# First FFN output: block products for the second and third pair of output tiles

### What does this kernel compute?

```python
def swiglu(u, w_in, w_out):          # w_in (1024, 2 x 2816), w_out (2816, 1024), float32
    a, b = split(u @ w_in)
    return (silu(a) * b) @ w_out
h = swiglu(modulate(x, 0), p['w_ffn1_in'], p['w_ffn1_out'])
x = layer_norm(ALPHA * x + 0.5 * gate[:, 0] * h, p['ln_gain'][0], p['ln_bias'][0])
```

### What does the change do?

The first pair of output tiles and the last keep their products. The second and third pair take their first eight K tiles as a 2 by 2 block product (two output tiles by two groups of four K tiles, two token halves) made of seven block products of 12 matmuls. For this, sums of the FFN's hidden values are made and split while the first pair is multiplied, and sums of weight blocks in each of the two pairs. A third buffer of raw weights (RX) lies behind the factors. The loop over pairs is written out on every engine. The diff, cut to its core:

```diff
+        over_f = ExitStack()
+        FR = sb("FR", [P, 8 * HK * HT], F32R, over_f)
+        over_f.close()
+        over_f2 = ExitStack()
+        FRF = sb("FRF", [P, 8 * HK * HT], F32, over_f2)
+        over_f2.close()
...
-            with pe.Fori(0, KT // 2 - 1) as it:
-                out_body(it)
+            out_body(0)
+            for p in (1, 2):
+                out_seven_pe(pe, p)
...
-            with act.Fori(0, KT // 2 - 1) as it:
-                for j in range(6):
-                    hi(act, *split_args(b, j + 1, it, 6))
+            for j in range(5):
+                if j == 3:
+                    out_factor_hi(act, 0)
+                    out_factor_hi(act, 1)
+                hi(act, *split_args(b, j + 1, 0, 6))
+            out_factor_hi(act, 2)
+            out_factor_hi(act, 3)
+            for p in (1, 2):
+                out_seven_act(act, p)
+            act.sem_inc(st_silu, 2 * OUTP)
+            hi(act, *split_args(b, 0, 3, 6))
...
-            with dve.Fori(0, KT // 2 - 1) as it:
-                out_body(it, lambda j: split_args(b, j + 1, it, 6))
-            nc.vector.drain()
+            for j in range(5):
+                lo(dve, *split_args(b, j + 1, 0, 6)[:2])
+                if j < 2:
+                    out_whole(j)
+                elif j == 2:
+                    out_factor_sum(dve, 0)
+                    dve.wait_ge(xsp, SEVEN[0].x0 + 2 * 16 * KT)
+                    residual(dve, 0, 0, 0, CH0[b] + (2 + 3))
+                    out_factor_sum(dve, 1)
+                elif j == 3:
+                    out_factor_sum(dve, 2)
+                    out_factor_sum(dve, 3)
+                    out_factor_lo(dve, 0)
+                else:
+                    out_factor_lo(dve, 1)
+                    out_factor_lo(dve, 2)
+            out_pair_begin(dve, 1)
+            out_odd_tile(dve, 0)
+            out_seven_dve(dve, 1)
+            out_pair_begin(dve, 2)
+            out_odd_tile(dve, 1)
+            out_seven_dve(dve, 2)
+            lo(dve, *split_args(b, 0, 3, 6)[:2])
+            out_odd_tile(dve, 2)
+            nc.vector.drain()
+            out_token_sum(2, 1)
+            nc.vector.drain()
+            dve.sem_inc(st_h, OUTP)
+            dve.sem_inc(st_h2, OUTP)
...
-            sp.wait_ge(chunk_mm, 2 + CH0[b])
+            sp.wait_ge(chunk_mm, 3 + CH0[b])
+            for p in (1, 2):
+                for j in range(6):
+                    n, slot, _full = split_args(b, j, p, 6)
+                    h, c = OUT_ORDER[j]
+                    k0, nk = sum(OUTK[:c]), OUTK[c]
+                    buf = RX if j == 2 else RAW[:, slot, :]
+                    source = w2v[:, k0:k0 + nk, (2 * p + h) * P:(2 * p + h + 1) * P]
+                    if j == 2:
+                        sp.wait_ge(raw_full[slot], split_args(b, 0, p, 6)[2])
+                        if p == 2:
+                            sp.wait_ge(split_done, CH0[b] + 6 + 2 + 3)
+                        sp.dma_start(buf[:, 0:nk * P].rearrange("p (k n) -> p k n", k=nk), source).then_inc(raw_full[slot], 16)
+                    else:
+                        load_chunk(sp, n, slot, [(buf[:, 0:nk * P].rearrange("p (k n) -> p k n", k=nk), source)])
...
+        OUT_ORDER = ((0, 0), (1, 0), (0, 1), (0, 2), (1, 1), (1, 2))
+        RX = AR2[:, 8 * HK * HT - WCH:AR2N]
+        OA, OU = T2[:, 0, LOW], T2[:, 0, HIGH]
+        OP = T2[:, 1, 2 * P:2 * P + HT]
+        OXS = MU[:, 0:BLK]
...
+        def out_whole(q):
+            nc.vector.tensor_tensor(out_region(FRF, q), HH[:, q * HK:(q + 1) * HK, :].bitcast(F32),
+                                    HL[:, q * HK:(q + 1) * HK, :].bitcast(F32), ALU.add)
+            nc.vector.drain()
+        def out_factor_sum(dve, n):
+            r1, r2 = out_region(FRF, 0), out_region(FRF, 1)
+            t1, t3, t2, t4 = (out_sum(FRF, q) for q in range(4))
+            out, x, y, op = ((t1, r1[:, :, HIGH], r1[:, :, LOW], ALU.subtract), (t3, r2[:, :, HIGH], r1[:, :, HIGH], ALU.subtract),
+                             (t2, t3, r1[:, :, LOW], ALU.add), (t4, r2[:, :, LOW], t2, ALU.subtract))[n]
+            if n >= 2:
+                dve.wait_ge(tf_made, 4 + n)
+            nc.vector.tensor_tensor(out, x, y, op).then_inc(tf_made, 1)
...
+        def out_factor_hi(act, n):
+            act.wait_ge(tf_made, 4 + max(2, n + 1))
+            nc.scalar.activation(out_factor_high(n), out_sum(FRF, n), ACT.Copy).then_inc(tb_hi, 1)
+        def out_factor_lo(dve, n):
+            dve.wait_ge(tb_hi, 4 + n + 1)
+            nc.vector.tensor_tensor(out_sum(FR, n), out_sum(FRF, n), out_factor_high(n).bitcast(F32),
+                                    ALU.subtract).then_inc(tb_split, 1)
...
+            ring = ((a, 0), (a, 1), (b, 0), (b, 1), (a, 0), (b, 0), (b, 1))
+            return (ra[:, 0], OXS, OXS, ra[:, 1], rb[:, 0], ra[:, 1], rb[:, 1]), ring, ra, rb
...
+            moving = ((HH[:, 0:HK, LOW], HL[:, 0:HK, LOW]), (out_factor_high(0), out_sum(FR, 0)),
+                      (out_factor_high(2), out_sum(FR, 2)), (HH[:, HK:KT, LOW], HL[:, HK:KT, LOW]),
+                      (out_factor_high(1), out_sum(FR, 1)), (HH[:, HK:KT, HIGH], HL[:, HK:KT, HIGH]),
+                      (out_factor_high(3), out_sum(FR, 3)))
...
+            for i, bank in enumerate((ba, bc, ba, bb, ba, bc, ba)):
+                if i < 5:
+                    pe.wait_ge(st_split, m + (7 if i == 4 else i + 1))
+                else:
+                    pe.wait_ge(split_done, n + i - 5 + 3)
+                if p == 1 and i in (1, 2, 6):
+                    pe.wait_ge(tb_split, 4 + (1, 3, 0, 0, 0, 4)[i - 1])
+                if i == 0:
+                    pe.wait_ge(slot_free[0], SL0[b][0] + 1 + p)
+                elif i == 2:
+                    pe.wait_ge(st_copy, 3 * q + 1)
+                elif i == 3:
+                    pe.wait_ge(slot_free[1], SL0[b][1] + 1 + p)
+                elif i == 4:
+                    pe.wait_ge(st_copy, 3 * q + 3)
+                elif i == 6:
+                    pe.wait_ge(st_sum, 3 * q + 1)
+                rh, rl = moving[i]
...
+        def out_seven_act(act, p):
+            q, m, n = out_base(p)
+            ba, bb, bc, bd = out_banks(p)
+            for i in range(4):
+                out_block_hi(act, p, i)
+            act.wait_ge(st_mm, m + 1)
+            nc.scalar.activation(OA, acc(ba), ACT.Copy).then_inc(st_copy, 1)
+            out_block_hi(act, p, 4)
+            act.wait_ge(st_mm, m + 2)
+            act.wait_ge(slot_free[1], SL0["ffn1_out"][1] + 1 + p)
+            nc.scalar.activation(OP, acc(bc), ACT.Copy).then_inc(st_copy, 1)
+            act.wait_ge(st_mm, m + 3)
+            nc.scalar.activation(OU, acc(ba), ACT.Copy).then_inc(st_copy, 1)
+            out_block_hi(act, p, 5)
+            out_block_hi(act, p, 6)
+            for j in range(2, 6):
+                nn, slot, full = split_args("ffn1_out", j, p, 6)
+                if j == 2:
+                    act.wait_ge(raw_full[slot], full)
+                    act.wait_ge(chunk_mm, nn + 1)
+                    nc.scalar.activation(WH[:, slot, 0:OUTK[1] * P], RX[:, 0:OUTK[1] * P], ACT.Copy).then_inc(hi_done, 1)
+                else:
+                    hi(act, nn, slot, full)
...
+        def out_pair_begin(dve, p):
+            q, m, n = out_base(p)
+            _blk, _ring, ra, rb = out_blocks()
+            slots = [(CH0["ffn1_out"] + j) % 2 for j in range(2)]
+            dve.wait_ge(raw_full[slots[1]], split_args("ffn1_out", 1, p, 6)[2])
+            if p > 1:
+                dve.wait_ge(st_s24, 2 * q)
+            nc.vector.tensor_tensor(OXS, rb[:, 0], rb[:, 1], ALU.add).then_inc(st_s13, 1)
+            out_block_lo(dve, p, 0)
+            dve.wait_ge(st_s13, 2 * q + 1)
+            nc.vector.tensor_tensor(rb[:, 0], ra[:, 0], rb[:, 0], ALU.subtract).then_inc(st_s13, 1)
+            out_block_lo(dve, p, 1)
+            dve.wait_ge(st_split, m + 2)
+            nc.vector.tensor_tensor(OXS, OXS, ra[:, 0], ALU.subtract).then_inc(st_s24, 1)
+            if p == 1:
+                out_factor_lo(dve, 3)
...
+        def out_odd_tile(dve, p):
+            q, m, n = out_base(p)
+            ba, bb, bc, bd = out_banks(p) if p else (2, 0, 0, 3)
+            dve.wait_ge(chunk_mm, n + 5 + 3)
+            if p:
+                nc.vector.tensor_tensor(OP, OP, acc(bd), ALU.add)
+                nc.vector.drain()
+            out_gated(2 * p + 1, acc(ba), OP if p else acc(bd), OU, OP)
+            nc.vector.drain()
+            for part, src in ((LOW, OU), (HIGH, OP)):
+                x = XT[:, 2 * p + 1, part]
+                last = nc.vector.scalar_tensor_tensor(out=x, in0=x, scalar=ALPHA, in1=src, op0=ALU.mult, op1=ALU.add)
+            last.then_inc(slot_free[1], 1)
...
+        def out_seven_dve(dve, p):
+            q, m, n = out_base(p)
+            _blk, _ring, ra, rb = out_blocks()
+            ba, bb, bc, bd = out_banks(p)
+            out_block_lo(dve, p, 2)
+            out_block_lo(dve, p, 3)
```

(155 more changed lines are left out.)

### Where does the old version spend its time?

How to read it: one execution, slowest core, us unless ns; L and a number is a source line. 1 busy time by engine, 2 the same in 40 slices (tenths; PEclk the granted TensorE clock), 3 DMA queues, 4 the chain that set the end, 5 groups by cost and what they waited for, 6 DMA issues and landing times.

```text
span 1256.1 us, 25111 instructions
## 1 busy us (share of the span) xinstructions
PE 1214.4 (97%) x9240; PEld 1081.9 (86%) x9240; DVE 828.1 (66%) x1514; ACT 585.7 (47%) x1051; POOL 193.3 (15%) x379
## 2 busy tenths in 40 slices
PE   5999999999999999999989998999999999999997
PEld 3899999999999999996556667989999999978775
DVE  2787778776433375242588866598888888733466
ACT  2365555555211144353466655246555565523443
POOL 3000000000000037642291060041000000140000
PEclk9999999999999989999999999989999999999999
DMA  9935555555722255668251074633333333384564
GB/s 289 286 105 182 156 180 162 175 168 161 239 85 80 79 132 116 156 167 250 65 133 54 2 215 124 200 99 97 93 101 101 92 90 89 114 281 130 166 185 126
DMA packets 222258, 179.85 MB, mean 143 GB/s; under 512 B 48200, under 2 KB 199544, under 8 KB 222089
## 3 DMA queue, kind: packets, MB, share of 16 engines
q1 hardware_dynamic: 215265, 160.28, 43.5%
q0 software_dynamic: 6896, 18.35, 4.9%
HBM read 169.47 MB, written 13.35 MB: 146 GB/s over the span
## 4 chain that ended last, share of the span: by engine, by line
PE 87%; DVE 6%; ACT 3%; DMA 2%; issue 1%; DVEq 1%; SPq 0%; ACTq 0%
PE ps L1488 34%; PE ps L366 21%; PE ps L1089 9%; PE ps L325 3%; PE ps L3012 2%; PE ps L1659 2%; PE ps L2176 1%; PE ps L3000 1%; PE ps L2193 1%; PE ps L308 1%; DMA AW<-in_w_ffn_out_dram 1%; PE ps L1711 1%; PE ps L2285 1%; PE ps L2166 1%; DMA AR<-in_x_sample_dram 1%
## 5 line engine op out<-in xcount | busy, mean ns | idle before, releaser
L1488 PE MATMUL ps<-UH,WH 128*128 128x288 f32 x640 | 190.5, 298 | 1.3 <-DVE RS L1586 1.3
L1488 PE MATMUL ps<-UH,WL 128*128 128x288 f32 x640 | 188.7, 295 | 0.0
L1488 PE MATMUL ps<-UL,WH 128*128 128x288 f32 x640 | 188.4, 294 | 0.0
L1488 PE MATMUL ps<-TB,WH 128*128 128x288 f32 x800 | 161.7, 294 | 0.0
L1436 DVE TENSOR_TENSOR WL<-RAW,WH 128x512 fp32r<-128x512 f32 x160 | 110.0, 687 | 34.6 <-ACT WH L1431 34.5
L1488 PEld LDWEIGHTS ps<-TB,WH 128*128 128x128 f32 x800 | 128.3, 187 | 0.0
L1488 PEld LDWEIGHTS ps<-UH,WH 128*128 128x128 f32 x640 | 120.1, 188 | 8.0 <-DVE T L1573 3.7
L285 DVE TENSOR_TENSOR WL<-RAW,WH 128x1024 fp32r<-128x1024 f32 x52 | 65.2, 1256 | 83.7 <-ACT WH L281 81.8
L1488 PEld LDWEIGHTS ps<-UL,WH 128*128 128x128 f32 x640 | 120.2, 188 | 0.0
L1488 PEld LDWEIGHTS ps<-UH,WL 128*128 128x128 f32 x640 | 120.1, 188 | 0.0
L281 ACT ACTIVATE WH<-RAW 128x1024 fp32r<-128x1024 f32 x53 | 55.9, 1057 | 137.7 <-PE ps L366 126.3
(11 more groups left out here) (465 smaller groups left out, 2675.7 us busy)
## 6 DMA issues: line engine op xcount, KB each, us to landing
AW<-in_w_ada_dram SPq DMA_DIRECT2D x42, 512.0 KB, 4.5
RAW<-in_w_ffn_in_dram SPq DMA_DIRECT2D x80, 256.0 KB, 2.9
RAW<-in_w_ffn_out_dram SPq DMA_DIRECT2D x36, 512.0 KB, 3.8
RAW<-in_w_ffn_in_dram SPq DMA_DIRECT2D x28, 512.0 KB, 3.9
AR<-in_w_ada_dram SPq DMA_DIRECT2D x7, 1024.0 KB, 11.8
RAW<-in_w_ffn_out_dram SPq DMA_DIRECT2D x16, 448.0 KB, 3.7
AR<-in_w_ada_dram SPq DMA_DIRECT2D x14, 512.0 KB, 6.4
RAW<-in_w_in_dram SPq DMA_DIRECT2D x28, 256.0 KB, 4.2
```

What stands on the lines that cost most here:

```text
L1488: mm = nc.tensor.matmul(acc(bank), W[g % 4][:, k * P:(k + 1) * P], R[:, k, :], start=(k == 0 and z == 0 and i in (0, 1, 3)), stop=(k == HK ...
```

### How long did it take before?

| | us |
|---|---|
| median of 3 runs | 1254.68 |
| lowest and highest | 1253.42, 1255.3 |
| the profiled execution's own time | 1257.72 |
| its span | 1256.1 |
| TensorE (PE) busy in it | 1214.4 (97%) |
| VectorE (DVE) busy | 828.1 (66%) |
| ScalarE (ACT) busy | 585.7 (47%) |

### Did it help?

Run time stayed within half a per cent, up by 0.20%.

| | before | with the change |
|---|---|---|
| median of 20 runs each, us | 1254.16 | 1257.05 |
| lowest and highest | 1251.72, 1258.26 | 1252.88, 1260.22 |
| profiled execution, its own time | 1257.72 | 1255.8 |
| its span | 1256.1 | 1254.2 |
| TensorE busy in it | 1214.4 | 1210.7 |

The ratio to the kernel before is 1.0020, interval 1.0011 to 1.0029: by this ratio the change costs about 2.5 us (1.4 to 3.6); the two medians differ by 2.9. The two profiled executions mislead: that of before is among its slower ones and that of after is faster than its median, so their spans must not be compared. The stage can be compared: from the start of ScalarE's copy that chunk 0 sets free (323.83 us before, 325.21 after) to TensorE's first wait in the layer norm behind the stage (matmul at 462.03 and at 464.11) it takes 138.20 us before and 138.90 after, 0.7 us more.

The account below looks back on a forecast made before the run. The prediction took TensorE to bound the stage and summed -3.2 (matmuls saved) + 2.4 + 2.1 + 0.3 (stalls) = +1.6 us, from 1254.7 to 1256.3 us. The range was 1253.6 to 1259.0 us.

Parts of the forecast that it names:

- The saving: Second and third pair: 84 instead of 96 matmuls each for the first eight K tiles, 3.2 us less.
- The first pause: First pair, chunk 4: split ready near 343.9 us, needed at 341.5, so TensorE stands for about 2.4 us.
- The second pause: Second pair's opening: VectorE's block 2 low part ready near 360.3 us, wanted near 358.2, a stall of 2.1 us.
- The third pair: Third pair, without factor work: at most 0.3 us of stall, its 2.8 us chain nearly fitting in 3.2 us.
- The forecast's way to a clear loss: Third pair stalls like the second, the even tile's work delaying its block sums: another 2 us, giving 1258.3 us.
- the price of a pause: TensorE's stalls in the stage: counted at their lengths, 2.4, 2.1 and 0.3 us, with matmuls at 0.132 us each.
- the forecast of +1.6: Whole kernel: the saving and three stalls sum to +1.6 us, so 1254.7 becomes 1256.3 us.

Follow-up runs that it names:

- the last two runs: Factors made but not used, with both factor copies behind chunk 4's copy, 0.9983 of the kernel before; and the unaltered change measured again, 1.0029.

### Why the prediction came out as it did

**Main cause.** The change costs about 2.5 us because ScalarE makes two copies of factors ahead of its copy of the first pair's chunk 4. TensorE, which bounds the stage, pauses 2.1 us there and runs at half rate behind the pause (28 matmuls in 5 us instead of 40, 1.6 us more). With only those two copies moved behind the chunk's copy, and the block products kept, the time went from 1.0020 of the kernel before (1.0029 when measured again) to 0.9985, which is 4.4 to 5.5 us. That the order is the cause is shown; how its price divides between the stage and the rest of the kernel is not.

**The saving, forecast at 3.2 us for 24 matmuls: right.** With the copies moved and one low part made later, TensorE never waits in the stage; it takes 134.89 us instead of 138.20 and the kernel 0.9976 of the time before.

**The first pause, forecast at 2.4 us: right in place and cause, 2.1 in size.** The forecast followed one chain through three engines: residual, second factor sum, two copies on ScalarE, the chunk's copy, its low part. ScalarE stood idle for 3.9 us between the end of chunk 2 and the first of these copies, so the engine was free and only its order was wrong.

**The second pause, forecast at 2.1 us at block 2 of the second pair: 0.1 in the trace of the change.** It was reckoned from a TensorE at full rate. The half-rate stretch behind the first pause made TensorE 1.6 us later, and VectorE was ready almost in time; at full rate TensorE would have waited an estimated 1.7 us (1.6 and 0.1). Where no slow stretch came, the pause did: 1.6 us with one factor copy ahead of the chunk's copy, 0.8 with both behind it.

**The third pair, forecast at 0.3 us at most: none.** TensorE shows no wait there. The forecast's way to a clear loss, a stall of the third pair as well, did not come.

**The step that failed** is the price of a pause: it was taken as its length, with matmuls at 0.132 us again right behind it. The slow stretch, which the forecast lacks, is worth 1.6 us, and it took the place of the second pause. The two misses nearly cancel. At the stage's end the trace has +0.7 us, less than the forecast of +1.6; the measured median has more, through time outside the stage of which the forecast said nothing. That +1.6 still lies inside the measured +1.4 to +3.6 is therefore in part luck.

**What stays open.** The stage accounts for +0.7 us, the whole kernel for +2.5 and, measured again, +3.6 (2.1 to 5.1). In that second measurement the mean granted clock of the executions was lower by 0.0026, worth 3.3 us if all of it were on the path; then -3.2 + 2.1 + 3.3 = +2.2, just inside the interval. Priced as the executions of the kernel before show it, the part outside the stage is nearer 0.9 us and the sum +1.4, outside it. Further slow stretches elsewhere in the kernel are thus a likely part of the rest; that is a sum, not an experiment. The two kernels that made the factors and never used them stand apart the other way: with the pause the stage took 2.15 us more and the kernel 0.2, without it the stage took the time of before and the kernel 2.1 us less, and no run shows where these 2 us come from. Why the clock falls behind the pause of 2.1 us with the change (both profiles) and not in the one profile where the same factors were made but never used, although the program is the same up to there, no run shows either; with one profile it may be chance. With no block products the pause cost 2.4 us, with them 4.4 to 5.5, but the intervals of the ratios are too wide to call that a difference.

### What carries over to other kernels?

Preparation for a cheaper product is itself on the path wherever it stands ahead, in an engine's order, of work that the bottleneck waits for; put it behind that work, even on an engine that is mostly idle. Price a pause of TensorE by its length and look at the granted clock right behind it: a stretch at the lower level hides in a busy share of 100% and shows in the count of matmuls. And look at what the pause does to the other engines: VectorE stood still for the same copy, which made a second pause further on. For changes of a few tenths of a per cent, compare the stage from one event to another, not the spans of two profiled executions, and take the price from the medians: here most of it lay outside the stage.

### What did the hardware show that was not expected?

Slow stretches also come and go between executions in the part behind this stage, where TensorE often waits. The table goes from the layer norm's first wait to the first matmul of the second FFN's block products. It counts the stretches of lowered clock between 480 and 800 us (read in steps of 5 us, steps that touch put together):

| slow stretches | kernel | us |
|---|---|---|
| none | factors made but not used, copies moved | 402.2 |
| one | factors made but not used; one copy moved; the change; copies moved and low part later | 405.0, 405.2, 405.6, 406.1 |
| two | copies moved; the change again; the kernel before | 408.1, 408.1, 408.6 |

About 3 us go with each, and the count sorts eight profiles without exception, whatever the kernel. The clock alone does not explain 3 us: a stretch such as 5 us at 0.66 holds 1.7 us of full clock. Part of the rest lies ahead of the counted stretches: in all three profiles with two, the 20 us from 460 had a mean clock of 0.74, in four of the other five 0.83. This part is why the profile of before (two stretches) has a longer span than that of the change (one): it is 3.0 us longer there. It may also be why single executions of one kernel spread over 6 us and more: of the 23 executions of the kernel before beside the last two runs, the fastest (1250.25 us) had a mean clock of 0.990 and the slowest (1257.89) 0.987. The Trainium skill, "TensorE: Matmul & The Clock Gate" (Part 1), says that the window of the clock gate runs freely and does not start anew with a kernel, so the same program can meet it differently from run to run; the spread of these 23 executions agrees, though no run isolates it.
